# First prompt score units and their operands moved into the sample attention, second key pages loaded into another buffer, and TensorE loops unrolled

## The diff under test

1. Three `Fori` loops of TensorE's program become Python loops, so their bodies are written out.
2. The second half of the cached key pages goes to a new place, over `k_T`, and is loaded once the last projection block is done. The first half stays.
3. The stores of the key/value rows are issued ahead of the sample loads. The first operands of the prompt move to where stored key rows (`kv_tok`) were, and GpSimd makes them all while the samples attend. ScalarE and VectorE made parts of them before.
4. The first three score units (`EARLY`) are done within the last sample tile; the other five of the lead follow the barrier. Banks of the units in the lead change, and the first compressed scores come after unit 3.

```diff
-            with pe.Fori(1, 3) as q:
+            for q in range(1, 3):
...
-            with pe.Fori(0, 3) as i:
+            for i in range(3):
...
+        (STK,), _ = over(o_at, ("pair_stage_k", [P, DB // 2, 2, KG * HD], F32))
+        def pair_rows(kv, h, j):
+            return STK[:, j] if (kv, h) == (0, 1) else STG[:, (0 if (kv, h) == (1, 0) else 4) + j]
...
+        (QA[0], QB[0]), e = over(kv_at, ("q_pair0", ...), ("q_row0", ...))
+        (KA0,), _ = over(kv_at + 2 * KV_S, ("k_hi_twice0", [P, 2, SEQ], F32R))
+        (KB0,), _ = over(kv_at + 4 * KV_S, ("k_lo_row0", [P, 2, SEQ], F32R))
...
 # samp_pe
                     probs(t - 1)
+                    if t == 3:
+                        unit(0)
                     values(t - 1)
             turn(2)
+            unit(1)
             probs(3)
+            unit(2)
             values(3)
             turn(3)
...
 # samp_act
+            act.preload_act_table_set(LOG_EXP)
...
             out_t(2)
+            act.wait_ge(S["log_gate"], 1)
+            L(act.activation(LGT[:, :, :], LGT[:, :, :], ACT.Ln), S["log_gate"], wait=False)
             turned(3)
+            unit(0)
             out(3)
+            unit(1)
             out_t(3)
+            unit(2)
...
 # samp_dve
+            unit(0)
             turned(3)
+            unit(1)
+            unit(2)
...
-        LEAD = 8
+        LEAD_BANKS = (0, 4, 2, 0, 2, 4, 0, 2)
+        LEAD, EARLY = len(LEAD_BANKS), 3
...
 # prompt_pe: scores(i)
-                back = 3 if i < LEAD else 2
-                if i >= back:
-                    pe.wait_ge(S["s_sum"], s_count(i - back))
+                if s_before(i) is not None:
+                    pe.wait_ge(S["s_sum"], s_count(s_before(i)))
+                elif s_banks(i) == 4:
+                    pe.wait_ge(S["ktb_a"], 8)
+                    pe.wait_ge(S["ktb_d"], 8)
+                else:
+                    pe.wait_ge(S["s_exp"], 9 + 3 * (s_banks(i) // 2))
...
+            def early():
+                pool.wait_ge(stores, 16 * N_KV_ST)
+                queries(0)
+                first_keys()
+                L(pool.tensor_scalar(LGT[:, :, :], GT[:, 0:QT, :], 1e-19, None, ALU.max), S["log_gate"], wait=False)
+                L(pool.memset(BDK[:, :, :], 0.0))
+                for half in range(2):
+                    L(pool.tensor_copy(BDK[half * HD:(half + 1) * HD, :, half * 32:(half + 1) * 32], CKP[:, :, :]),
+                      S["cmp_blocks"])
...
 # nsa_pe
             end_phase(pe, 1)
-            samp_pe(pe)
+            unit, rest = prompt_pe(pe)
+            samp_pe(pe, unit)
             end_phase(pe, 2)
-            prompt_pe(pe)
+            rest()
...
 # sync
-                    for h in range(2):
-                        sp.wait_ge(w_lo, S_CMP + 1 + h)
-                        nsa_pair_loads(sp, 0, h)
+                    sp.wait_ge(w_lo, S_CMP + 1)
+                    nsa_pair_loads(sp, 0, 0)
+                    sp.wait_ge(blk_full, B_WO)
+                    nsa_pair_loads(sp, 0, 1)
+                    sp.wait_ge(w_lo, S_CMP + 2)
                     for h in range(2):
                         sp.wait_ge(S["xt_full"], 4 * h + 4)
                         nsa_pair_loads(sp, 1, h)
+                    sp.wait_ge(S["k_roped"], 2)
+                    sp.wait_ge(blk_free, B_WO)
+                    nsa_kv_stores(sp)
                     sp.wait_ge(S["xt_full"], first_bank(5))
                     nsa_sample_loads(sp, 0)
```

More of the change, by code:

```diff
@@ L248, in trunk @@
         QA, QB = [None] * 3, [None] * 3
-        (QA[0], QA[1], QA[2], QB[0], QB[1]), e = over(xt_at, *[(f"q_pair{i}", [P, 2, SEQ], F32R) for i in range(3)],
-                                                      *[(f"q_row{i}", [P, 2, SEQ], F32R) for i in range(2)])
+        KV_S = NTT * 256 * 4
+        (QA[0], QB[0]), e = over(kv_at, ("q_pair0", [P, 2, SEQ], F32R), ("q_row0", [P, 2, SEQ], F32R))
+        assert e <= kv_at + 2 * KV_S, e
+        (KA0,), _ = over(kv_at + 2 * KV_S, ("k_hi_twice0", [P, 2, SEQ], F32R))
+        (KB0,), _ = over(kv_at + 4 * KV_S, ("k_lo_row0", [P, 2, SEQ], F32R))
+        (QA[1], QA[2], QB[1]), e = over(xt_at, *[(n, [P, 2, SEQ], F32R) for n in ("q_pair1", "q_pair2", "q_row1")])
         assert e <= o_end, (e, o_end)
[L252 to L255, removed]
+        (KA1,), _ = over(wh_at, ("k_hi_twice1", [P, 2, SEQ], F32R))
+        (KB1,), _ = over(wl_at, ("k_lo_row1", [P, 2, SEQ], F32R))
         KA, KB = (KA0, KA1), (KB0, KB1)
@@ L259, in trunk @@
         (PT, QB[2]), e = over(t_at, ("pT", [P, 2, 2, SEQ], F32), ("q_row2", [P, 2, SEQ], F32R))
-        (LGT,), e = over(e, ("log_gates", [P, QT, 48], F32))
         assert e <= t_at + 6 * 2176, e
@@ L263, in trunk @@
         assert e <= p_at + 4096
-        (BDK, ), e = over(p_at + 4096, ("ck_blocks", [P, KG, 64], F32))
+        (BDK, LGT), e = over(p_at + 4096, ("ck_blocks", [P, KG, 64], F32), ("log_gates", [P, QT, 48], F32))
         assert e <= p_at + 6144
@@ L299, in trunk @@
             "s_pt", "pta", "ptb", "s_o", "os_ready", "s_ot", "ots_ready",
-            "cmp_blocks", "q_cast", "c_qk", "c_in", "c_shift", "c_exp", "c_scaled", "c_T", "c_T_used", "log_gate",
+            "cmp_blocks", "c_qk", "c_in", "c_shift", "c_exp", "c_scaled", "c_T", "c_T_used", "log_gate",
             "k_ready", "q_ready", "s_full", "s_shift", "s_sum", "s_log", "m_ready", "m_T", "m_rows",
@@ L831, in nsa_pair_loads @@
                 for pg in range(NPAGE):
-                    page_load(sp, STG[pg * 64:(pg + 1) * 64, (1 - h) * 4 + b % 4, :, :], ("cache_k_cmp", "cache_v_cmp")[kv], b, pg,
+                    page_load(sp, pair_rows(kv, h, b % 4)[pg * 64:(pg + 1) * 64], ("cache_k_cmp", "cache_v_cmp")[kv], b, pg,
                               lambda v: v.rearrange("o (q r) g d -> (o q) r (g d)", r=2)).then_inc(ld_stg[b], 16)
@@ L885, in turned_q @@
                 for hh, cc in enumerate(HALVES):
-                    x = QC[:, ds(c, 1), cc].rearrange("p o n -> p (o n)")
+                    x = QC[:, c, cc]
                     m = pe.matmul(PS[:, 4 + 2 * h + hh, 0:HT], CST[:, C_ROT:C_ROT + P], x, start=True, stop=True)
@@ L1033, in transposes @@
                                 m = pe.matmul(PS[r * HD:(r + 1) * HD, 4 + tb % 4, g * P:(g + 1) * P],
-                                              STG[:, (1 - h) * 4 + j, r, g * HD:(g + 1) * HD], ID, start=True, stop=True)
+                                              pair_rows(kv, h, j)[:, r, g * HD:(g + 1) * HD], ID, start=True, stop=True)
                     else:
@@ L1227, in trunk, with samp_pe @@
         O_S = PS[:, 7, 3 * P:4 * P]
-        def samp_pe(pe):
+        def samp_pe(pe, unit):
             def keys(t):
@@ L1313, in samp_pe, with samp_act @@
                     probs(t - 1)
+                    if t == 3:
+                        unit(0)
                     values(t - 1)
             turn(2)
+            unit(1)
             probs(3)
+            unit(2)
             values(3)
             turn(3)
-        def samp_act(act, L):
+        def samp_act(act, L, unit):
+            act.preload_act_table_set(LOG_EXP)
             def keys(t):
@@ L1361, in samp_act, with samp_dve @@
             out_t(2)
+            act.wait_ge(S["log_gate"], 1)
+            L(act.activation(LGT[:, :, :], LGT[:, :, :], ACT.Ln), S["log_gate"], wait=False)
             turned(3)
+            unit(0)
             out(3)
+            unit(1)
             out_t(3)
-        def samp_dve(dve, L):
+            unit(2)
+        def samp_dve(dve, L, unit):
             def keys(t):
@@ L1433, in s_banks, with s_before @@
         def s_banks(i):
-            return 2 * (i % 3) if i < LEAD else 2 * (i % 2)
+            return LEAD_BANKS[i] if i < LEAD else 2 * (i % 2)
+        def s_before(i):
+            return max((n for n in range(i) if s_banks(n) == s_banks(i)), default=None)
         CMP_TURN = {3: 0, 13: 1, 25: 2, 37: 3}
@@ L1557, in values, with rest, steps @@
                 m.then_inc(S["pv_full"], 1)
[L1559 to L1578, removed]
-        def prompt_act(act, L):
[L1581 to L1587, removed]
+            def rest():
+                for i in range(EARLY, LEAD):
+                    scores(i)
+                    if i == EARLY:
+                        pe.wait_ge(S["cmp_blocks"], 2)
+                        cmp_scores(0, None)
+                steps()
+            def steps():
+                for p in range(N_T):
+                    if p == 0:
+                        for hd in m_slot(0):
+                            shifts(hd, 0)
+                    turned(p)
+                    if p + LEAD < N_S:
+                        scores(p + LEAD)
+                    if p:
+                        for hd in m_slot(p):
+                            shifts(hd, p)
+                        if p in CMP_TURN:
+                            cmp_turn(CMP_TURN[p], p)
+                        if p in CMP_AT:
+                            cmp_scores(CMP_AT[p], p)
```

(108 more changed lines are left out.)

## The program it belongs to

```python
def nsa_mixer(u, q_offset, past..., w_in, ...):   # cut to what matters here
    # q, six k/v projections and gates; rotary on q and on the selected and window keys
    ck = compress(concat([pk_c, k_c]), pe_k, wk1, wk2)      # blocks of 32 keys, stride 16
    cv = compress(concat([pv_c, v_c]), pe_v, wv1, wv2)
    p_c = masked_softmax(q_c @ ck.T * scale, c_end <= qp);  o_c = p_c @ cv
    # all selection blocks fit in n_top here, so both branches are causal attention
    p_s = masked_softmax(q_r @ ks.T * scale, causal);       o_s = p_s @ vs
    p_w = masked_softmax(q_r @ kw.T * scale, window);       o_w = p_w @ vw
    o = g[0] * o_c + g[1] * o_s + g[2] * o_w
    return o @ w_o, (k_c, v_c, k_s, v_s, k_w, v_w)          # the k/v rows are outputs too
```

## Where the time went without the edit

| what | before |
|---|---|
| median of 3 runs | 1718.05 us |
| profiled execution | 1716.57 us, span 1714.7 us |
| PE busy | 1630.0 us (95%) |
| DVE, ACT, POOL busy | 822.6, 648.5, 98.6 us |
| share of PE in the chain that ended last | 86% |
| mean granted clock of TensorE | 0.973 |

### One profiled run, no edit

The page is one execution under the profiler, slowest core; times in us unless marked ns, Lnnn a source line. Parts: engine busy times, 40 slices in busy tenths (PEclk is TensorE's granted clock), DMA queues, the critical chain, the costliest instruction groups (busy, mean ns, idle before and its releaser), DMA issues.

```text
span 1714.7 us, 32302 instructions
## 1 busy us (share of the span) xinstructions
PE 1630.0 (95%) x13788; PEld 1491.3 (87%) x13788; DVE 822.6 (48%) x1058; ACT 648.5 (38%) x1118; POOL 98.6 (6%) x125
## 2 busy tenths in 40 slices
PE   8999889999999999999989779999899999999998
PEld 7777789999999998999988445556899999999988
DVE  6988536433343346633333465653463432434462
ACT  5454544222232324412232365664342221323242
POOL 1000000000000000100430032210000000000000
PEclk9999999999999999999999779999899999999999
DMA  7533152323222322321236200002223232222221
GB/s 210 143 110 90 52 184 75 99 75 99 74 98 74 99 79 70 97 83 58 66 99 212 89 1 1 1 14 75 74 74 99 75 99 76 94 80 94 80 75 53
DMA packets 139616, 145.59 MB, mean 85 GB/s; under 512 B 6562, under 2 KB 131314, under 8 KB 139279
## 3 DMA queue, kind: packets, MB, share of 16 engines
q1 hardware_dynamic: 138207, 136.94, 25.6%
q0 software_dynamic: 1280, 6.75, 1.2%
HBM read 130.79 MB, written 10.87 MB: 83 GB/s over the span
## 4 chain that ended last, share of the span: by engine, by line
PE 86%; DVE 7%; ACT 4%; issue 2%; DMA 1%; SPq 0%; POOL 0%; DVEq 0%; ACTq 0%; POOLq 0%
PE ps L383 63%; PE ps L447 2%; PE ps L1058 2%; PE ps L907 2%; PE ps L906 2%; PE ps L908 2%; PE ps L1550 2%; PE ps L1530 1%; PE ps L1532 1%; PE ps L1477 1%; PE ps L500 1%; DVE resid L550 1%; DVE w_lo L368 1%; PE ps L1475 1%; DVE neg_max L1660 1%
## 5 line engine op out<-in xcount | busy, mean ns | idle before, releaser
L383 PE MATMUL ps<-x_hi,w_hi 128*128 128x272 f32 x1664 | 352.1, 293 | 27.2 <-DVE x_lo L537 12.2
L383 PE MATMUL ps<-x_hi,w_lo 128*128 128x272 f32 x1664 | 348.9, 292 | 1.9 <-issue 1.9
L383 PE MATMUL ps<-x_lo,w_hi 128*128 128x272 f32 x1664 | 348.1, 291 | 0.0
L368 DVE TENSOR_TENSOR w_lo<-w_raw,w_hi 128x2048 fp32r<-128x2048 f32 x101 | 233.8, 2315 | 144.3 <-ACT w_hi L363 142.4
L383 PEld LDWEIGHTS ps<-x_hi,w_hi 128*128 128x128 f32 x1664 | 266.1, 192 | 35.8 <-issue 29.5
L363 ACT ACTIVATE w_hi<-w_raw 128x2048 fp32r<-128x2048 f32 x101 | 192.7, 1908 | 242.4 <-PE ps L383 238.9
L383 PE MATMUL ps<-hid_hi,w_hi 128*128 128x272 f32 x1280 | 265.3, 289 | 2.2 <-DVE hid_lo L1826 1.5
L383 PEld LDWEIGHTS ps<-x_lo,w_hi 128*128 128x128 f32 x1664 | 266.6, 192 | 0.0
L383 PEld LDWEIGHTS ps<-x_hi,w_lo 128*128 128x128 f32 x1664 | 264.7, 192 | 2.1 <-issue 2.1
L383 PE MATMUL ps<-hid_hi,w_lo 128*128 128x272 f32 x1280 | 265.1, 289 | 0.0
L383 PE MATMUL ps<-hid_lo,w_hi 128*128 128x272 f32 x1280 | 264.0, 288 | 0.0
(11 more groups left out here) (363 smaller groups left out, 2112.7 us busy)
## 6 DMA issues: line engine op xcount, KB each, us to landing
w_raw<-in_ffn_w_in SPq DMA_DIRECT2D x64, 512.0 KB, 4.6
w_raw<-in_ffn_w_out SPq DMA_DIRECT2D x64, 512.0 KB, 4.2
w_raw<-in_nsa_w_in SPq DMA_DIRECT2D x20, 512.0 KB, 4.5
w_raw<-in_ple_w_gate SPq DMA_DIRECT2D x16, 512.0 KB, 4.0
w_raw<-in_conv_w_in SPq DMA_DIRECT2D x15, 512.0 KB, 5.5
w_raw<-in_conv_w_out SPq DMA_DIRECT2D x8, 512.0 KB, 4.0
w_raw<-in_nsa_w_o SPq DMA_DIRECT2D x8, 512.0 KB, 4.5
conv_in_turned<-conv_in SPq DMA_DIRECT2D x16, 203.2 KB, 2.6
```

Source lines behind the costliest of these rows:

```text
L368: dve.tensor_tensor(WL[par][:, :], RAW[par][:, :], WH[par][:, :].bitcast(F32), ALU.subtract)\
L383: m = pe.matmul(o_, w[par][:, wcols:wcols + P], x[:, k, c_], start=f, stop=l)
```

## Forecast, written ahead of the run

TensorE was taken to bound the kernel nearly everywhere. Gains of 8.5 us at the barrier, 2 for page loads and 1.5 for loops sum to 12 us, giving 1706 us, range 1699 to 1714.

## Timing with the edit

Faster: a run takes 1.3% less time than it did.

The kernel after takes 1694.32 us (median of 4 runs, 1693.39 to 1696.72), against 1717.47 us for the kernel before in the same comparison. The ratio is 0.9867 with a 95% interval of 0.985 to 0.9884, so 23.2 us are gone. The forecast was 1706 us with a range down to 1699 us: right in direction, half of the size, and outside the range.

A forecast was written before the change was run, and what follows sets the result against it.

The forecast's parts named there:

- The units among the samples: Last sample tile: running three score units on a gappy chain through ScalarE and VectorE was charged 3 us.
- The fourth unit 11.6 us sooner behind the samples: Barrier between sample and prompt attention: with operands and three units done early, the fourth starts near 981, not 992.60.
- the ladder: Maxima, sums, logarithm and shift behind the barrier, up to the first turned scores: 15 us that mostly stays.
- The loops: TensorE's written-out loops: at most the 3.6 us of issue waits on the large products removed; 1.5 us taken.
- The page loads: Cached key pages: one wait of 3.3 us, of which an earlier second half gives back about 2.
- The stores ahead of the sample loads: Key/value row stores: should fit while the queue waited for the compression; nothing put down.
- The fear that GpSimd, behind the stores, would be late: Last sample tile: operands not ready, TensorE waits, sample loads late; uses up 12 us, about 1722 us; slower 0.04.

## Afterwards

### Why the prediction was wrong

**The main cause.** The kernel after is 23.2 us faster (1694.32 against 1717.47 us), and the larger part comes from three places. The largest is the move of the prompt's first operands and score units into the sample attention: with it alone the kernel took 1707.28 us against 1716.89 us, and its trace has 12.4 us less between the last compression product and the first turned scores. Writing out the loops alone gave 1710.01 us, and the second key pages in their new place alone 1712.51 us. The medians of the parts add up to 20.9 us. The forecast put 8.5, 1.5 and 2 us on the same three places; the traces of the kernels before and after differ there by 12.3, 5.8 and 3.4 us. The forecast took stops at their length and the clock as neutral, and in each place a part of what it missed is clock. That is the mechanism that it lacked.

**The units among the samples: the step that failed most.** The prediction charged 3 us for three score units on a sample chain that is full of short gaps. The sample stage became 5.6 us shorter instead (45.5 to 39.9 us), an error of 8.6 us in one term. Without the units the last 10 us of the stage ran at a granted clock of 0.50 and the stage took 43.4 us. With only their products put on TensorE, unused, it ran at 1.00 and took 39.9 us, the same as with the real units. So 3.5 of the 5.6 us are shown to be the units' products and the clock that they keep up. From 30 to 35 us after the last compression product TensorE was busy 3.65 us without the units, and the clock fell to a mean of 0.69; with them it was busy 4.44 us, and the clock stayed at 1.00. At half clock every matmul on the chain takes longer, as sixteen value products of the last tile show, without the units and in the kernel after:

```profile
965.64 1.08 PE L1293 MATMUL ps<-vs_n,p_sT 128*32 128x128 f32 x16 [0.74 <-ACT p_sT L1345]
```

```profile
968.78 0.65 PE L1293 MATMUL ps<-vs_n,p_sT 128*32 128x128 f32 x16
```

The added work cost the stage nothing and restored the clock. The other 2.1 us (45.5 to 43.4 us) are not the units'. Before the change the stage had a dip ahead of their place:

```profile
946.00:957.00 11.00, 9.28 (x123) 0.55 0.61 202
```

That dip was in both traces that have the page loads and the samples as before, and in none of those that change either; with the page loads alone the stage took 43.0 us. Why it goes is not settled, as the store queue, a table load of ScalarE and the start of the stage move with it.

The Trainium skill, "TensorE: Matmul & The Clock Gate", section "What's actually happening", says that the throttled state is the default and activity releases it. The windows agree: 0.50 in the last 10 us without the added products, 1.00 with them.

**The fourth unit 11.6 us sooner behind the samples: right, but the ladder was not.** Measured from the samples' last transpose it came 12.0 us sooner (3.2 us behind it and not 15.2). The prediction then let the 15 us from there to the first turned scores stay. They became 20.4 us, so 6.7 of the 12.0 us are left. The critical chain of the kernel after shows the place (start us, us, what):

```profile
977.04 3.31 PE ps L1514 x16
...
985.26 1.23 DVE neg_max L1687
986.48 0.60 DVE soft_cmp L1710
987.11 0.65 DVE soft_cmp L1711
987.79 0.26 DVE soft_cmp L1712
988.08 0.36 DVE soft_cmp L1713
988.46 1.15 DVE p_c L1714
989.61 1.16 DVE log_sum L1723
```

The compressed scores (L1514), once done while TensorE waited for operands, now stand between the fourth and the fifth unit, at half clock, for 3.31 us. With them the compressed softmax came later. It stood ahead of the second head's shift in the kernel before too, but VectorE began it 0.85 us after the start of the fourth unit (992.60 us), and now begins it 5.9 us after it (974.49 us), as its first instruction shows, before and after:

```profile
993.45 0.68 DVE L1674 TENSOR_TENSOR p_c<-ps,consts 128x512 f32<-128x512 f32 x1
```

```profile
980.38 0.69 DVE L1701 TENSOR_TENSOR p_c<-ps,consts 128x512 f32<-128x512 f32 x1 [2.08 <-PE ps L1514]
```

Its second part, from 986.48 to 989.6 us, now lies on the critical chain after TensorE has run out of units, and TensorE waits 6.4 us for the shift behind it, where it waited 2.0 us. That the place of the compressed scores is the reason is read from these two traces; no kernel changed it alone. Keeping the units behind the barrier made the whole stretch from the samples' last transpose 26.0 us, so of its 6.7 us some 2.4 are the units' and 4.3 come with the operands made early, which also take the table load out of the way.

**The loops: 1.5 us forecast, 5.8 us in the trace.** The prediction took the 3.6 us of waits on issue as the most that they could give. It missed that one of the two stops at the turn of the second MLP's loop is put down to VectorE. Together they are 1.72 + 1.87 us, and some 3.4 us at half clock follow. Both stops are in all three traces with the loop and in none of those without it, and the stretch of the second MLP took 359.5 to 360.2 us with the loop and 354.1 to 354.2 us without, in eight traces. The Trainium skill, "Runtime: NRT & Kernel Launch", section "Instruction fetch mechanics", says that a taken branch whose target is no longer held stalls the engine on a fetch. The traces agree as far as they go: from 1400 to 1450 us the DMA queue that the profile calls instruction moved six packets with the loop and three with the loops written out (packets, MB, share), and one came just ahead of each of the two stops, near 1435 and 1438 us. The same pair is in the other two traces with the loop. For which engine they were, and that TensorE waited for them, the profile does not say.

```profile
q8 instruction: 6, 0.10, 0.9%
```

```profile
q8 instruction: 3, 0.05, 0.4%
```

**The page loads: 2 us forecast, 3.4 us in the trace.** The forecast of 2 us was right for the wait itself, and the clock behind it was left out. TensorE still waits 1.42 us at this place, now for an operand of VectorE, so 1.9 us of the wait went; the products behind it took 5.25 us, in part at half clock (0.66 from 875 to 880 us), and now take 3.71 us at full clock, 1.5 us less. Before and after:

```profile
875.60 5.25 PE L1033 MATMUL ps<-consts,pair_stage 128*64 128x128 f32 x64 [3.35 <-DMA pair_stage<-in_cache_k_cmp]
```

```profile
876.62 3.71 PE L1038 MATMUL ps<-consts,pair_stage_k 128*64 128x128 f32 x64 [1.42 <-DVE pairT_lo L1181]
```

With this part alone the sample stage was 2.5 us shorter as well, and the ladder behind it 1.6 us longer.

**The stores ahead of the sample loads: right.** Nothing was put down for them. The fear that GpSimd, behind the stores, would be late with the operands did not come true either: the first unit ran at 961.71 us without a wait. The sample loads were in time, and the stage ran to the same products without a new wait for a DMA.

**What no term of the forecast held.** The rest of the prompt became 1.3 us shorter and the end of the kernel 1.7 us. Both had a dip of the clock that both traces of the kernel after lack. Ten us from the prompt and ten from the end, of the kernel before and then of the kernel after:

```profile
1027.70:1037.70 10.00, 9.69 (x56) 0.83 0.01 2
1649.00:1659.00 10.00, 7.69 (x47) 0.83 0.01 2
```

```profile
1014.90:1024.90 10.00, 9.69 (x67) 1.00 0.01 2
1629.10:1639.10 10.00, 7.68 (x59) 1.00 0.01 2
```

At the same places the six traces of the other kernels show 0.66 to 0.83 in the prompt and 0.83 at the end. Which part of the change takes these dips away stays open.

**The range.** Its fast end was 19 us below the kernel before, and 23.2 us came. It left the granted clock a few us to either side, and counted none of the half clock that stood behind each stop. In the places where the clock was followed up its gains all fall on the fast side: 3.5 us in the samples, some 2 us behind the loop's stops, 1.5 us behind the page wait.

### What to carry to other kernels

Where a stage of short, dependent matmuls shows a granted clock below 1.00, work moved into its gaps can have a negative price, as here: reckon with the stage's length at full clock too, and not only with its present length plus the work. Count a stop of TensorE as its length plus the half clock behind it, and look at all stops at a loop's turn, whatever engine they are put down to. When a wait disappears, ask what was done for free during it; that work has to find a new place.

### What the runs showed of the hardware

- Twelve score products with their masks kept the clock at 1.00 and made a stage of 43.4 us shorter by 3.5 us, with no use of their results. TensorE was busy 15.16 of the stage's last 20 us without them, the last 10 us at half clock, and 17.09 us at full clock with them.
- The turn of one hardware loop cost 5.4 to 6.1 us in the second MLP. The same loop in the first MLP shows no such stop: the waits of TensorE from 290 to 770 us in the kernel before are these three, and in the kernel after the same.

```profile
PE ps L383 <- ACT ple_proj L695: 2.8, 3, 2.2
PE ps L383 <- ACT tmp L715: 0.7, 1, 0.7
PE ps L500 <- DVE rstd L496: 0.2, 1, 0.2
```

  The instruction queue tells the two apart. From 450 to 530 us, which is the second round of the first MLP's loop, it moved no packet in the kernel before, and five with the loops written out:

```profile
q8 instruction: 5, 0.08, 0.4%
```

  As far as this queue shows, that round fetched nothing, while the second MLP's loop fetched again at its turn. Why the same body is fetched again in one place and not in the other stays open.
- The length of a stage repeated to 0.1 or 0.2 us in many traces (89.3 or 89.4 us for the key/value projections in all eight), while whole executions of one kernel spread by up to 13.5 us (1708.89 to 1722.34 for the kernel before over 25 runs). The Trainium skill, "TensorE: Matmul & The Clock Gate", section "What's actually happening", says that one kernel shows a different number of slow matmuls at its start from run to run. The two profiles of the kernel after agree with it: they are 5.3 us apart with equal samples, and their clock in the first 60 us was 0.94 and 0.97. Comparing stages told the causes apart where medians could not.
